# One transformer forward pass of two blocks: reordered opening, reordered operand splits, and a rearranged entry to the two expert layers

## The diff under test

*Opening.* VectorE makes the first four shares, then `fold` and both norm diagonals, then the other four shares. TensorE does `norm_turn` first and `ada_fill` after it, into bank Y. ScalarE applies the norm before it splits the second and third unit. ScalarE's `early` loads become three (the first 2048 biases, one gain table, one row); the other bias columns join GpSimd's `small` list, and the `gm` loads (now two) go to GpSimd too. GpSimd starts both lists only after the first two vectors are added up. The softplus chain moves behind five more splits.

*Expert layers.* The router is held as weights, 64 columns for each half of K, with h streaming: partitions 0 to 63 of bank M sum half of K, 64 to 127 the other. ScalarE copies this (`score_halves`), and two products with `fold` (two stacked identities) add the halves and turn them to tokens, between the two column halves of the shared gate product. VectorE splits the shared hidden values before the ranks. The shared down products stand before the gathers, `blocks_before` between them, and the four gathers go to banks U, G, B, M. Overflow place j takes block number 31 - j//4 - 8*(j%4). The scatter of column half 0 waits for bank U alone, and the last scatter takes half 0 of both token tiles first.

*Splits.* At the end of attention, of the FFNs and of the hybrid mixer one `next_lo` moves from before the update to after the second norm diagonal. The norm of the last expert layer is taken tile by tile in the last loop of the first block. The gates of the mixer start with bank U, and one `next_lo` moves ahead of the wait for the root.

```diff
-    seq = ["rank"] + [f"g0_{f}" for f in range(4)] + ["S0", "prefix"]
+    seq = ["rank", "prefix", "g0_3", "S0"]
...
+def gate_bank(hd):
+    return "UG"[hd % 2]
...
-            eng.iota(over_at[:], [[-1, OVER]], OVER - 1, 0, allow_small_or_imprecise_dtypes=True)
+            eng.iota(over_at[:], [[-1, OVER // 4], [-OVER // 4, 4]], OVER - 1, 0, allow_small_or_imprecise_dtypes=True)
...
+            eng.wait_ge(ada_ready, FILLS["ada_first"][1])
+            for dst, src in gm:
+                eng.dma_start(dst, src).then_inc(gm_in, 16)
             for dst, src in small:
                 eng.dma_start(dst, src, allow_slow_non_contiguous=True).then_inc(small_in, 16)
...
-            next_hi(SPLIT - 1)
-            norm_out(0, [(h, coef[:, 0], vec(0))], 1)
-            next_hi()
+            next_hi()
+            norm_out(0, [(h, coef[:, 0], vec(0))], 1)
+            next_hi(SPLIT - 1)
...
+                wait_full(eng, "M", f"moe{m}halves")
+                eng.activation(score_halves, bank["M"][:, 0, :], ACT.Copy).then_inc(drained["M"], 1)
...
                 def scatter(p, t, half):
-                    wait_drained(eng, "B", pairs, p)
+                    wait_drained(eng, "U", f"{key}down{p}") if half == 0 else wait_drained(eng, "B", pairs, p)
...
+                def token_scores():
+                    wait_drained(eng, "M", key + "halves")
+                    for t in range(TT):
+                        last = mm(Mf[:, 0, t * E:(t + 1) * E], lhsT=score_halves[:, t * P:(t + 1) * P], rhs=fold, start=True,
+                                  stop=True)
+                    last.then_inc(filled["M"], 1)
...
-                for f in range(4):
-                    gather(0, f)
-                    if f == 0:
-                        rows = split_rows(b.at["down", key])
-                    shared_down(rows, parts, f)
+                rows = split_rows(b.at["down", key])
+                for n in range(4):
+                    shared_down(rows, parts, n)
+                blocks_before()
+                for f, bk in enumerate("UGBM"):
+                    gather(0, f, bk)
                 slot_tables(0)
-                blocks_before()
...
-                for t in range(TT):
-                    for half in range(2):
-                        scatter(NP - 1, t, half)
+                for t, half in ((0, 0), (1, 0), (0, 1), (1, 1)):
+                    scatter(NP - 1, t, half)
...
-            ada_fill("ada_first")
             norm_turn(0)
-
-            eng.wait_ge(gm_in, 16 * 3)
+            ada_fill("ada_first", "Y")
+            eng.wait_ge(early_in, 16 * len(early))
...
-                for t in range(TT):
-                    for k in range(K):
-                        last = mm(bank["M"][:, 0, t * E:(t + 1) * E], lhsT=h[:, k, t * P:(t + 1) * P],
-                                  rhs=router[:, m, k, :], start=(k == 0), stop=(k == K - 1))
+                for k in range(K // 2):
+                    for half in range(2):
+                        rows = slice(half * E, (half + 1) * E)
+                        last = mm(bank["M"][rows, 0, :], lhsT=router[:, m, half * K // 2 + k, :],
+                                  rhs=h[:, half * K // 2 + k, :], start=(k == 0), stop=(k == K // 2 - 1), skip_group_check=True)
...
-                            bk = pair_bank(hd)
+                            bk = gate_bank(hd)
...
-                next_lo(1 if n == 0 else 2, turn)
+                next_lo(1 if n in (0, FF_UNITS - 1) else 2, turn)
...
+                rows_rest(0)
+                wait_drained(eng, "G", key)
+                wait_done(eng, b.at["unit", key] + 1)
+                eng.wait_ge(rows_ready, b.at["down", key])
+                eng.tensor_tensor(hidden, silu, bank["U"][:], ALU.mult).then_inc(drained["U"], 1)
+                wait_drained(eng, "U", key)
+                split(hidden, b.at["down", key])
...
                 choose(0)
+                rows_rest(1).then_inc(xr_ready, 1)
+                wait_full(eng, "M", key + "prefix")
+                eng.tensor_copy(count[:, 3:4], Mf[0:E, 0, 0:1]).then_inc(drained["M"], 1)
...
-                    if t == 0:
-                        norm_scale(2 + 2 * m, (0,))
+                    if t == 0 and m == 0:
+                        norm_scale(2, (0,))
...
-            for n in range(ADA_FIRST):
+            for n in range(ADA_FIRST // 2):
+                add_share(n)
+            eng.wait_ge(consts, 1)
+            eng.tensor_tensor(fold, ident[:, 0:E], ident[:, E:2 * E], ALU.add)
+            norm_scale(0, (0, 1))
+            for n in range(ADA_FIRST // 2, ADA_FIRST):
                 add_share(n)
             next_lo(shared=False)
...
                 norm_scale(1 + 2 * m)
+                if m:
+                    next_lo()
                 split_h(h, "norm_" + NORMS[1 + 2 * m])
...
-                    if q:
+                    if q in (1, 2):
                         next_lo()
...
-            norm_scale(4)
             eng.wait_ge(final_in, 16)
             for t in range(TT):
+                norm_scale(4, (t,))
...
                 norm_scale(6 + 3 * l)
+                next_lo()
                 split_h(h, "norm_" + NORMS[6 + 3 * l])
...
-                next_lo()
+                next_lo(2)
                 eng.wait_ge(decay_ready, l + 1)
                 eng.wait_ge(root_ready, l + 1)
                 link(eng.tensor_tensor(ia, ia, tl, ALU.mult))
-                next_lo()
```

More of the change, by code:

```diff
@@ L165, in book_all @@
         key = f"moe{m}"
+        b.own("M", key + "halves")
         b.own("M", key + "scores")
         b.swiglu(key, 1)
+        for f, bk in enumerate("UGB"):
+            b.own(bk, f"{key}g0_{f}")
         for event in m_order(m):
@@ L351, in build @@
         rank = area(768, TT, E)
+        score_halves = area(1024, S)
+        fold = area(16384, E)
         over_rank = area(896, TT, OVER)
@@ L447, in build @@
         final_in = sem("final_in")
-        filled = {n: sem("filled" + n) for n in "GUBM"}
+        filled = {n: sem("filled" + n) for n in "YGUBM"}
         drained = {n: sem("drained" + n) for n in "YGUBM"}
@@ L952, in _ @@
                        .then_inc(drained[bk], 1)
+                    if f == 5:
+                        eng.wait_ge(soft_a, 1)
+                        eng.activation(sp[:, 1], sp[:, 0], ACT.Exp, scale=-1.0).then_inc(soft_b, 1)
                 else:
@@ L1143, in up_matmuls @@
                                      k == 0, k == K - 1)
+                    if c == 0 and between is not None:
+                        between()
                 last.then_inc(unit_done, 1)
@@ L1505, in _ @@
                 ready = 4 * (1 if m == 0 else 4)
-                wait_free(eng, "M", key + "scores")
+                wait_free(eng, "M", key + "halves")
                 for bk in "GUB":
@@ L1897, in experts @@
                 choose(0)
-                wait_drained(eng, "G", key)
-                wait_done(eng, b.at["unit", key] + 1)
-                eng.wait_ge(rows_ready, b.at["down", key])
-                eng.tensor_tensor(hidden, silu, bank["U"][:], ALU.mult).then_inc(drained["U"], 1)
-                wait_drained(eng, "U", key)
-                split(hidden, b.at["down", key])
+                rows_rest(1).then_inc(xr_ready, 1)
+                wait_full(eng, "M", key + "prefix")
+                eng.tensor_copy(count[:, 3:4], Mf[0:E, 0, 0:1]).then_inc(drained["M"], 1)
+                wait_drained(eng, "M", key + "prefix")
                 link(eng.tensor_tensor(wtok, score, taken, ALU.mult))
@@ L1963, in coefficient, with modulation @@
                                          op0=ALU.add, op1=ALU.mult).then_inc(coef_ready, 1)
-            def modulation(fill):
-                wait_full(eng, "M", fill)
+            def modulation(fill, bk="M"):
+                wait_full(eng, bk, fill)
                 vs = sorted(VECTORS[slice(*FILLS[fill])])
@@ L1973, in modulation @@
                         z += 1
-                    o = eng.tensor_tensor(ada[:, v * K:z * K], bank["M"][:, 0, v * K:z * K], adab[:, v * K:z * K], ALU.add)
-                o.then_inc(drained["M"], 1)
-                wait_drained(eng, "M", fill)
+                    o = eng.tensor_tensor(ada[:, v * K:z * K], bank[bk][:, 0, v * K:z * K], adab[:, v * K:z * K], ALU.add)
+                o.then_inc(drained[bk], 1)
+                wait_drained(eng, bk, fill)
             def late_modulation(i):
@@ L1984, in _ @@
             eng.wait_ge(early_in, 16 * len(early))
-            modulation("ada_first")
+            modulation("ada_first", "Y")
             coefficient(0, 0, 1)
-            eng.wait_ge(consts, 1)
-            norm_scale(0, (0, 1))
             split_h(h, "norm_in")
```

72 lines of the change are left out of this document (35 added, 37 removed).

## The program it belongs to

```
scores = sigmoid(x @ w_router)              # 64 experts
choice = scores + bias; keep 4 of 8 groups; take the top 8 experts of each token
routed = sum over the 8 of weight * swiglu(x, gate[e], up[e], down[e])
out    = routed + swiglu(x, shared gate, shared up, shared down)
```

## The kernel as it stood

| what | value |
|---|---|
| median of three runs | 3234.35 us |
| profiled execution, its span | 3232.2 us, 3230.7 us |
| TensorE busy | 3077.8 us (95%) |
| VectorE, ScalarE, GpSimd busy | 1551.4, 1054.6, 219.4 us |
| mean granted TensorE clock | 0.978 of full |
| data moved by DMA | 770.45 MB, 238 GB/s on average |

### One profiled run, no edit

How to read it: one execution, slowest core, us unless ns; L and a number is a source line. 1 busy time by engine, 2 the same in 40 slices (tenths; PEclk the granted TensorE clock), 3 DMA queues, 4 the chain that set the end, 5 groups by cost and what they waited for, 6 DMA issues and landing times.

```text
span 3230.7 us, 42788 instructions
## 1 busy us (share of the span) xinstructions
PE 3077.8 (95%) x17552; PEld 2136.6 (66%) x17552; DVE 1551.4 (48%) x2508; ACT 1054.6 (33%) x1424; POOL 219.4 (7%) x257
## 2 busy tenths in 40 slices
PE   4999999999999889999999998999899999999998
PEld 4977444444444866444444444999779999997898
DVE  5755334444442564232224224557675454578554
ACT  2413222222222453222222223334634343354333
POOL 3000111111111000111111100000000000000000
PEclk9989999999999999999999999999999999999999
DMA  9643878888899426777768996554355555444453
GB/s 266 232 170 128 332 274 340 351 327 321 348 392 385 131 95 242 274 283 277 274 261 344 367 380 245 193 183 155 131 182 170 182 180 191 157 153 173 154 192 104
DMA packets 276656, 770.45 MB, mean 238 GB/s; under 512 B 38418, under 2 KB 189026, under 8 KB 213251
## 3 DMA queue, kind: packets, MB, share of 16 engines
q1 hardware_dynamic: 236016, 715.17, 60.0%
q0 software_dynamic: 28960, 44.86, 3.8%
q10 hardware_dynamic: 11508, 7.98, 0.9%
HBM read 924.08 MB, written 1.05 MB: 286 GB/s over the span
## 4 chain that ended last, share of the span: by engine, by line
PE 56%; DVE 3%; ACT 2%; DMA 1%; issue 1%; DVEq 0%; ACTq 0%; POOLq 0%
PE G L1332 10%; PE G L1129 4%; PE Y L1129 4%; PE G L1130 4%; PE U L1129 4%; PE G L1131 4%; PE U L1130 4%; PE U L1131 4%; PE Y L1130 4%; PE Y L1131 4%; PE U L1352 3%; PE B L1352 3%; PE M L1312 1%; PE Y L1363 1%; PE Y L1362 1%; DMA wide<-in_moe_w_down_dram,over_row 1%
## 5 line engine op out<-in xcount | busy, mean ns | idle before, releaser
L1691 DVE TENSOR_TENSOR part_lo<-ring,part_hi 128x2048 fp32r<-128x2048 f32 x240 | 548.5, 2289 | 416.1 <-ACT part_hi L835 414.4
L1332 PE MATMUL G<-wide,gathered 128*64 128x512 f32 x2368 | 680.9, 595 | 0.0
L835 ACT ACTIVATE part_hi<-ring 128x2048 fp32r<-128x2048 f32 x240 | 459.1, 1914 | 497.3 <-PE Y L1131 319.5
L1332 PEld LDWEIGHTS G<-wide,gathered 128*64 128x64 f32 x2368 | 207.3, 137 | 257.9 <-issue 257.9
L1332 PE MATMUL G<-arena,gathered 128*64 128x512 f32 x704 | 312.3, 595 | 0.3 <-DMA arena<-in_moe_w_up_dram 0.3
L1129 PE MATMUL U<-h_hi,part_hi 128*128 128x256 f32 x1024 | 290.5, 284 | 4.2 <-DVE part_lo L1691 2.1
L1129 PE MATMUL G<-h_hi,part_hi 128*128 128x256 f32 x1024 | 291.9, 285 | 1.1 <-DVE h_lo L1722 1.1
L1130 PE MATMUL U<-h_lo,part_hi 128*128 128x256 f32 x1024 | 290.1, 283 | 0.0
L1131 PE MATMUL U<-h_hi,part_lo 128*128 128x256 f32 x1024 | 290.1, 283 | 0.0
L1130 PE MATMUL G<-h_lo,part_hi 128*128 128x256 f32 x1024 | 290.0, 283 | 0.0
L1131 PE MATMUL G<-h_hi,part_lo 128*128 128x256 f32 x1024 | 289.9, 283 | 0.0
(11 more groups left out here) (434 smaller groups left out, 5419.6 us busy)
## 6 DMA issues: line engine op xcount, KB each, us to landing
ring<-in_ffn_w_up_dram SPq DMA_DIRECT2D x88, 1024.0 KB, 5.3
arena<-in_moe_w_down_dram SPq DMA_DIRECT2D x86, 1024.0 KB, 7.6
wide<-in_moe_w_gate_dram SPq DMA_DIRECT2D x84, 1024.0 KB, 6.9
wide<-in_moe_w_up_dram SPq DMA_DIRECT2D x84, 1024.0 KB, 9.0
arena<-in_moe_w_gate_dram SPq DMA_DIRECT2D x44, 1024.0 KB, 6.1
arena<-in_moe_w_up_dram SPq DMA_DIRECT2D x44, 1024.0 KB, 8.3
ring<-in_ffn_w_down_dram SPq DMA_DIRECT2D x44, 1024.0 KB, 4.8
wide<-in_moe_w_down_dram SPq DMA_DIRECT2D x42, 1024.0 KB, 7.0
```

The source lines that it names most:

```text
L835: eng.activation(part_hi[:, n % SPLIT, :], ring[:, slot, :], ACT.Copy).then_inc(hi_ready, 1)
L1332: last = mm(bank["G"][rows], lhsT=gathered[p // 2 % 2][:, k, at:at + SLOTS], rhs=units[tile][:, :, k, :], start=(k == 0), stop=(k == K - 1 ...
L1691: eng.tensor_tensor(part_lo[:, n % SPLIT, :], ring[:, slot, :], part_hi[:, n % SPLIT, :].bitcast(F32), ALU.subtract).then_inc(lo_ready, 1)
```

## Forecast, written ahead of the run

TensorE, busy 95% of the span, was taken to bound the kernel. The terms summed to 52.7 us, and 3234.35 less that gives 3182 us; forecast range 3168 to 3190 (chance 0.62), all bounds 3161 to 3221.

## On the chip

New time over old: 0.9841, so faster.

The kernel after took 3183.59 us (median of four runs, 3180.82 to 3184.36), the kernel before 3233.1 beside it: the ratio is 0.9841, 95% interval 0.9826 to 0.9855. The forecast was 3182. The profiled execution has a span of 3181.5 us, 49.2 less than before. TensorE's busy time fell by 7.5 us only; the other 42 are idle time (153 us before, 111 after), as the prediction expected.

A forecast was written before the change was run, and what follows sets the result against it.

The forecast's parts named there:

- Opening, -16: Start of the kernel: norm between the shares and later small list bring the first product 20 us earlier, 4 lost after.
- Rival 1: Opening: GpSimd's small list starves the weight ring after TensorE starts; gain 4 us instead of 16, 3194 us; chance 0.2.
- Rival 4: Opening: VectorE locks out GpSimd, issues take twice as long, about 16 us lost, 3198 us; chance 0.04.
- First entry, -6.6: Entry of the first expert layer: ranks 1.8 us earlier, 3.3 saved behind them, 1.5 for a clock drop that goes.
- Second entry, -8: Entry of the second expert layer: same edits, router products removed at half clock worth 2 to 5 us more.
- Ends, -11.1: Stage ends: FFNs and mixers 7 us together, attention 1.5, second expert layer 2.6 by scaling tile by tile.
- Mixers, -5: Hybrid mixers: two drain waits and the 5.6 us split wait go, but VectorE behind the root is late next.
- Blocks, -6: Overflow blocks, spread out in the expert layers: 6.1 us of waits and 1.7 of clock drop go, 1 to 2 come.
- What bounds the kernel: Whole kernel: TensorE is busy 95%, the next engine 48%; only its 153 us idle and slower stretches can be given back.

The follow-up runs named there:

- the seven traces: Traces of the kernel after and six experiments with one and the same opening; they reach the first router at 259.5 to 265.2 us, 262.7 in the mean.
- blocks-in-turn trace: The kernel after with the overflow blocks numbered 31 - j again: 3197.96 us, ratio 0.9889.
- the early root: The kernel after, but ScalarE takes the hybrid mixer's root behind the first of four rounded units, not the second: 3173.17 us, ratio 0.9815.
- the list first: The kernel after, but GpSimd starts its two lists of small loads at once, not behind the first eight shares: 3189.42 us, ratio 0.9861.

## Afterwards

### Why the prediction was right, and where its steps were not

The time came out within 2 us, and the steps add up nearly as forecast (48 of 52.7). That it is so close is in part luck: two misses, 4 us at the first entry and 2 in the opening, are made up in part by the blocks (2.3), and the opening alone ends 5.7 us apart in traces that share it.

*Opening, -16.* Measured -13.8, and -12.7 over the seven traces. The first product came at 41 as worked out. (11.3 and 8 x 2.6 and 0.8 make 32.9 and not the 32.5 of the sum; the shares ended at 31.97.) The loss behind it was 4 in my sum, and was 6.6 (7.6 in the mean), of which some 5 have a cause that I left out: I counted the 35 small loads, but not that ScalarE's queue, freed from the wait for the softplus, now issues the two 1 MB broadcasts at 43.1 instead of 72.4. Without them the list costs little: from the first product to the first router it then takes 215.7 us (214.2 before), and the router comes at 255.8 to 256.4 in all four kernels that issue them behind the fifth unit. Rival 1 had the right place and half the cause.

Rival 4 is out: an issue takes as long beside two of VectorE's splits (45.35 to 49.84 in the kernel after) as the same load's beside the shares of the kernel before. Timeline of GpSimd, before and then after:

```profile
13.57 0.77 POOL L786 DMA_DIRECT2D poolb<-in_pool_b_dram  x1
```

```profile
45.60 0.76 POOL L801 DMA_DIRECT2D poolb<-in_pool_b_dram  x1
```

The Trainium skill (SBUF — State Buffer, "SBUF: two separate sides") warns of VectorE locking GpSimd out in some modes; this trace does not show it for VectorE's splits.

*First entry, -6.6.* Measured -2.65: the step that failed. The 16.7 us from the ranks to the first expert product held the drop of the clock at 295, and 13.4 was put together from durations at full clock; the 1.5 for the drop was thus in the 3.3 already, and I counted it again. Nor did the drop go: after, it comes at 278, and the stretch takes 15.35 us, 1.4 less than before; in traces without a drop in it, it takes 13.77, near the 13.4. Whole entries without a drop are 4.2 shorter than that of before, which has one. The term for the router was 1.8 and is 1.24: each of the eight products shows as two instructions, and the 16 take 1.95 us and not 1.15.

*Second entry, -8.* Measured -8.4; the old router alone brings 4.3 of it back, the old order behind the ranks 3.4 with a drop of the clock.

*Ends, -11.1.* About 10.2: FFN ends 1.5 each (forecast 1.35), mixer ends 1.5, attention 1.0 (1.5), second expert layer 1.8 (2.6). In the last I overlooked a split that stands between the update and the scale in both kernels. Timeline of VectorE after, against the earlier trace rows:

```profile
1964.21 2.28 DVE L1716 TENSOR_TENSOR part_lo<-ring,part_hi 128x2048 fp32r<-128x2048 f32 x1
```

*Mixers, -5.* Measured -4.8 without the ends (3.3 in the blocks-in-turn trace, whose mixers are the same). The waits that were to be late next were forecast at 3.0 and 2.6 us and are 3.23 and 0.61, so the second was put 2 us too long; the early root shows that VectorE behind ScalarE's root was what they waited for.

*Blocks, -6.* Measured -8.3, and 8.8 when undone: I left 1 to 2 us for late loads, and one wait of 0.36 is left; the low end of my bounds (-7.8) was too tight.

*What bounds the kernel.* Right: no engine but TensorE, and what was given back is its idle time.

### What to carry to other kernels

When a wait is taken out of a queue, follow everything that stood behind it on that queue, large loads above all: they move forward into a stretch that may be full already. Before a drop of the clock is credited, look whether the stretch that it lies in has been summed up at full clock; and credit it with a chance, since it comes and goes with the same code. Where several terms of 1 to 2 us are to be told apart, compare the starts of the same products in the traces and not the medians.

### What was not expected of the hardware

Half clock from 32.3 to 45.9 us, and in every trace in which the list starts late (from 30.3 to 33.2, 13.7 us each; with the list first from 36.5, 20.5 us): it starts while TensorE sums up the vectors in products of one column, behind 8 us of the norm, and goes on beyond its idle time of 1.68 us. The first 24 weight products take 5.42 us in it, later ones 3.13. What sets it off was not tried.

The kernel before, which has the same sums between long idle times, says nothing on it. In every trace the first record of the clock is a rise to full, at 25.5 us in the kernel after and at 56.3 in the kernel before, and the norm's products are recorded with 0.444 us each (median) ahead of it and with 0.402 behind it. In the later stretches of the kernel after they have 0.444 at half clock and 0.402 at full. So TensorE was at half clock ahead of that first record, where a window shows 1.00, and the sums of the kernel before lie there. From 56.3 on its clock was full until 141.7.

The drop at the first entry, with the same instructions in the same order, starts 0.5 us ahead of the router (three traces), 16.5 us behind it, at the shared down product (two), or does not come (two): 1.4 to 1.6 us between kernels none of whose edits touches the entry. Which of the three a trace shows was not traced to a cause.
